# The first token sum of the block products: three VectorE sums and a low half per row block, given to GpSimd

**Trace summary.** How to read it: one execution, slowest core, us unless ns; L and a number is a source line. 1 busy time by engine, 2 the same in 40 slices (tenths; PEclk the granted TensorE clock), 3 DMA queues, 4 the chain that set the end, 5 groups by cost and what they waited for, 6 DMA issues and landing times.

```text
span 1277.2 us, 20394 instructions
## 1 busy us (share of the span) xinstructions
PE 1235.0 (97%) x7958; PEld 1095.2 (86%) x7958; DVE 702.8 (55%) x1456; ACT 509.5 (40%) x1120; POOL 121.6 (10%) x205
## 2 busy tenths in 40 slices
PE   6999999999999999999989999999999999999998
PEld 5788889988778887788978889888999999999877
DVE  5672435555884223437774343433776654556796
ACT  5552323444674234335653244333334332201430
POOL 0000000000113000000001100000000000467100
PEclk9999999999999999999989999999999999999999
DMA  8432111110005421101121241244524259542233
GB/s 266 152 128 91 33 50 55 34 34 17 24 7 159 161 102 53 33 11 40 52 83 59 62 138 47 74 161 135 177 69 124 82 178 337 195 142 91 71 96 114
DMA packets 106578, 125.73 MB, mean 98 GB/s; under 512 B 10227, under 2 KB 76851, under 8 KB 106099
## 3 DMA queue, kind: packets, MB, share of 16 engines
q1 hardware_dynamic: 91570, 99.39, 24.5%
q10 hardware_dynamic: 11808, 13.37, 3.0%
q0 software_dynamic: 3104, 11.67, 2.5%
HBM read 94.92 MB, written 29.49 MB: 97 GB/s over the span
## 4 chain that ended last, share of the span: by engine, by line
PE 87%; DVE 8%; ACT 3%; issue 2%; DMA 0%; ACTq 0%; DVEq 0%
PE heavy L1096 12%; PE heavy L1098 12%; PE heavy L1097 12%; PE heavy L1122 6%; PE heavy L1124 6%; PE heavy L1123 6%; PE scores L1221 3%; PE attended L1246 2%; PE scores L1602 2%; PE scores L1604 2%; PE scores L1603 2%; PE heavy L1602 1%; PE heavy L1603 1%; PE heavy L1604 1%; PE transposed L1235 1%
## 5 line engine op out<-in xcount | busy, mean ns | idle before, releaser
L1096 PE MATMUL heavy<-h_hi,rc_hi 128*128 128x364 f32 (+1 forms) x456 | 155.4, 341 | 0.0
L1097 PE MATMUL heavy<-h_lo,rc_hi 128*128 128x364 f32 (+1 forms) x456 | 149.7, 328 | 0.0
L1098 PE MATMUL heavy<-h_hi,rc_lo 128*128 128x364 f32 (+1 forms) x456 | 149.7, 328 | 0.0
L1724 ACT ACTIVATE arena<-heavy 128x364 f32<-128x364 f32 (+1 forms) x78 | 36.7, 471 | 148.1 <-PE heavy L1098 142.4
L1096 PE MATMUL heavy<-h_hi,rp_hi 128*128 128x364 f32 (+1 forms) x264 | 89.7, 340 | 2.8 <-ACT arena L1724 2.8
L1096 PEld LDWEIGHTS heavy<-h_hi,rc_hi 128*128 128x128 f32 x456 | 86.1, 189 | 4.6 <-issue 3.6
L824 POOL TENSOR_TENSOR merged<-merged,arena 128x364 f32<-128x364 f32 (+1 forms) x48 | 66.3, 1382 | 220.3 <-DVE arena L2318 218.4
L1098 PE MATMUL heavy<-h_hi,rp_lo 128*128 128x364 f32 (+1 forms) x264 | 87.3, 331 | 0.0
L1097 PE MATMUL heavy<-h_lo,rp_hi 128*128 128x364 f32 (+1 forms) x264 | 87.2, 330 | 0.0
L1097 PEld LDWEIGHTS heavy<-h_lo,rc_hi 128*128 128x128 f32 x456 | 86.0, 189 | 0.0
L1098 PEld LDWEIGHTS heavy<-h_hi,rc_lo 128*128 128x128 f32 x456 | 85.8, 188 | 0.0
(11 more groups left out here) (564 smaller groups left out, 3334.7 us busy)
## 6 DMA issues: line engine op xcount, KB each, us to landing
arena<-kept_tanh SPq DMA_DIRECT2D x24, 544.0 KB, 4.4
rc_whole<-w_in SPq DMA_DIRECT2D x19, 512.0 KB, 4.0
ru_whole<-w_branch SPq DMA_DIRECT2D x24, 256.0 KB, 3.1
rp_whole<-w_in SPq DMA_DIRECT2D x11, 512.0 KB, 4.2
kept_tanh<-arena ACTq DMA_DIRECT2D x40, 136.0 KB, 1.8
out<-arena POOLq DMA_DIRECT2D x20, 256.0 KB, 2.3
gw_whole<-w_in SPq DMA_DIRECT2D x10, 512.0 KB, 5.2
kept_tanh<-arena ACTq DMA_DIRECT2D x28, 182.0 KB, 1.9
```

What stands on the lines that cost most here:

```text
L1096: nc.tensor.matmul(out, a_hi, b_hi, start=(x == 0), stop=False)
L1097: nc.tensor.matmul(out, a_hi, b_lo, start=False, stop=False)
L1098: end = nc.tensor.matmul(out, a_lo, b_hi, start=False, stop=(x == len(terms) - 1))
```

**Starting point.**

- time, median of 3 runs (lowest to highest): 1278.82 us (1277.62 to 1279.86)
- the profiled execution: time / span: 1279.01 us / 1277.2 us
- busy: PE, DVE, ACT, POOL: 1235.0 (97%), 702.8 (55%), 509.5 (40%), 121.6 us (10%)
- the chain that ended last, by engine: PE 87%, DVE 8%, ACT 3%, issue 2%
- 745 to 885 us (memory attention): PE, DVE, ACT, POOL busy: 135.54, 54.83, 52.85, 0.00 of 140 us
- DVE `gt_whole` sums in that stretch, 12 of 128x544: about 715 ns each
- DVE low half `gt_lo`, 128x544: about 717 ns each
- POOL additions `merged`, 128x364, 48 of them (from about 1140 us): mean 1382 ns
- DVE 128x1024 subtraction beside POOL's additions (1151.41 us): 1.22 us
- DVE 128x1024 subtraction `rp_lo` with POOL idle (796.17 us): 1.23 us

**Task.**

```python
h = rmsnorm(x, norm_x)
proj = h @ w_in                     # (T, 1024) @ (1024, 7696)
(aq, ak, av, az, gq, gk, gv, gz, gr, mq, mz, gl) = jnp.split(proj, ...)
...
# M) cross-attention into 256 memory tokens
mq = rmsnorm(mq.reshape(B, T, M_HEADS, M_DIM), g_qm)
s = jnp.einsum('bthd,bmhd->bhtm', mq, mem_k) * (M_DIM ** -0.5)
p = jax.nn.softmax(s, axis=-1)
om = jnp.einsum('bhtm,bmhd->bthd', p, mem_v)
um = (om.reshape(B, T, M_WIDTH) * jax.nn.silu(mz)) @ w_branch[2]
...
g_a, g_b, g_m = jnp.split(gl, N_BRANCH, axis=-1)     # 3 x 1024 columns of merge gates
merged = jax.nn.sigmoid(g_a) * ua + jax.nn.sigmoid(g_b) * ub + jax.nn.sigmoid(g_m) * um
y = x + merged @ w_o
```

**Change tried.** The three sums of each of the four row blocks, and the four low halves of this token sum, are taken out of VectorE's program and put into GpSimd's, behind its last store of the gate path and a wait for the last product of stage Q. ScalarE's rounding stays where it is. VectorE waits for the four low halves before its work of stage G.

```diff
@@ GpSimd's program
             keep_gate_path(PT)
+
+            hv_wait_full(pool, STAGE["Q"][-1])
+            halves = {(k, right): [v[:, k, HALF:T] if right else v[:, k, 0:HALF] for v in (h_hi.bitcast(F32), h_lo.bitcast(F32))]
+                      for k in range(4) for right in range(2)}
+            for k in range(4):
+                whole = GT[1][2][:, k, :]
+                settle(pool.tensor_tensor(out=whole, in0=halves[k, 1][0], in1=halves[k, 0][0], op=ALU.subtract))
+                settle(pool.tensor_tensor(out=whole, in0=whole, in1=halves[k, 1][1], op=ALU.add))
+                pool.tensor_tensor(out=whole, in0=whole, in1=halves[k, 0][1], op=ALU.subtract).then_inc(s_made, 1)
+            for k in range(4):
+                pool.wait_ge(t_high, k + 1)
+                pool.tensor_tensor(out=GT[1][1][:, k, :], in0=GT[1][2][:, k, :], in1=GT[1][0][:, k, :].bitcast(F32),
+                                   op=ALU.subtract).then_inc(t_split, 1)
 
             pool.wait_ge(tr_free, TRN["mo", 1] + 1)
@@ VectorE's program, prompt steps
                 m_tail(i)
-                half_made(1, i // 3, i % 3)
@@ sample steps
                     m_page_evict(b + 2)
-                if b < 4:
-                    half_made(1, (PT + b) // 3, (PT + b) % 3)
-                else:
-                    half_low(1, b - 4)
                 if b == 5:
                     m_sample_tail(0)
@@ before stage G's sums
+            dve.wait_ge(t_split, 4)
             for x, n in enumerate(STAGE["G"]):
```

**Predicted.** TensorE was taken to bound the memory attention, busy 135.5 of 140 us. From 1278.8 us, 0.8 and 0.6 us were subtracted, giving 1277.4 us, range 1275.8 to 1279.2.

**Outcome.** New time over old: 1.0059, so slower.

The changed kernel took 1284.92 us (median of 5 runs, 1284.24 to 1286.21) against 1277.62 us for the kernel before in the same comparison (5 runs, 1272.88 to 1279.86): ratio 1.0059, 95% interval 1.0038 to 1.0080. A second comparison gave 1284.60 against 1279.44 us, ratio 1.0042 (1.0029 to 1.0055). The change made the kernel slower by 0.4 to 0.6%.

What follows compares the result with a forecast made beforehand.

Steps and rivals of the forecast that it cites:

- VectorE's 1.22 us subtraction: Near the end of the kernel: it was no longer beside GpSimd's additions; no time was put on it.
- The way to a slower kernel: Memory attention: GpSimd's traffic slows softmax operations by half, 0.6 us more in three or four steps, about 1280.8 us; slower 0.05.
- The GpSimd time: GpSimd's 12 sums of 544 columns: about 2.1 to 2.8 us each, from about 745 us, all done by 780.
- three times 0.27 us: After every second prompt step, a sum before the softmax weights delays TensorE's transposes; three such steps give back 0.8 us.
- 0.6 us at the first sample step: The sum at 825.83 us delays the key copy TensorE waits for; without it 0.6 us come back.

**Why the prediction was wrong.**

The change moved twelve sums and four low halves of 128 x 544 elements from VectorE to GpSimd. The kernel was predicted at 1277.4 us, in a range of 1275.8 to 1279.2, and took 1284.9 us against 1277.6 before (ratio 1.0059, 1.0038 to 1.0080; 1.0042 when it was compared again).

**The main cause.** While GpSimd runs a sum that reads SBUF, VectorE's operation with two SBUF inputs, or its scaling of an SBUF tile by a per-partition factor, stands still until that sum is over, if it starts behind it. Started in one unbroken row of 17.6 us, 739.22 to 756.82 us, the twelve sums met the four operations that make the first step's softmax weights: 4.74 us instead of 1.14. TensorE, which had one gate product to cover the softmax, waited 3.96 us instead of 1.33 and then ran at 1.2 instead of 2.4 GHz for a while (granted clock of 745 to 760 us: 0.89 for 1.00). Matmul by matmul, the slower subtraction cost 1.2 us and the slower weights 4.3 us (2.6 of waiting, 1.7 of lower clock), and 1.6 us came back afterwards, which leaves 3.9. With each of the sixteen GpSimd operations held back until VectorE had finished one more step's weights, the kernel took 1275.69 us against 1279.30 for the kernel before (ratio 0.9982, 0.9961 to 1.0003). With the sums started after the first step's weights, the second step's took 4.80 us and the kernel 1283.48. With only the first step's weights made by ScalarE, which is not held up (1.70 us for the four, beside the same sums), it took 1278.64.

The Trainium skill, in "SBUF — State Buffer", section "Who interferes with whom", says this as a rule: VectorE and GpSimd share one pair of SBUF ports, a VectorE instruction with two SBUF inputs contends with a GpSimd instruction that reads SBUF, VectorE's two-port modes (open to `tensor_scalar`) contend with GpSimd too, `tensor_reduce` never does, and "Issue order, not op shape, decides who blocks". The traces agree: 2.41 for 1.23 us with two SBUF inputs, 4.74 for 1.14 us for the scalings (in which mode they ran, no run shows), 1.21 for 1.22 us for the maximum, and the order as told next.

**The step that failed** was the sentence that VectorE's 1.22 us subtraction was no longer beside GpSimd's additions near the end of the kernel, read as a sign that VectorE is not slowed. VectorE's subtraction had started at 1151.41 us and GpSimd's addition at 1151.57, so there VectorE was first and GpSimd was the one that waited: its addition took 1.88 us. Additions beside which VectorE ran nothing took 0.96 to 0.98 us, and those begun 0.16 us behind a VectorE subtraction of 0.68 us took 1.35:

```profile
1147.58 0.96 POOL L824 TENSOR_TENSOR merged<-merged,arena 128x360 f32<-128x360 f32 x1 [0.98 <-DVE arena L2318]
1149.58 1.35 POOL L824 TENSOR_TENSOR merged<-merged,arena 128x364 f32<-128x364 f32 x1 [1.04 <-DVE arena L2318]
```

The row was evidence of contention, and was taken for evidence against it. The other order, GpSimd first, is rare in that stage, but the same trace of the kernel before has it 32 us later:

```profile
1183.46 0.98 POOL L824 TENSOR_TENSOR merged<-merged,arena 128x364 f32<-128x364 f32 x1 [1.02 <-DVE arena L2318]
```

```profile
1183.64 1.34 DVE L2247 TENSOR_TENSOR oa_lo<-merged,oa_hi 128x512 fp32r<-128x512 f32 x1 [0.26 <-ACT oa_hi L2181]
```

VectorE's subtraction of 512 columns, 0.68 us in most places, took 1.34 us there and ended 0.54 us behind GpSimd's addition. So the cost could have been read before the change was made.

**The way to a slower kernel was named but sized wrongly.** It was put at softmax operations half as long again, 0.6 us in three or four steps, 1280.8 us, with a chance of 0.05. (Added to the forecast 1277.4 us that is 1279.2 to 1279.8; 1280.8 leaves out the gain of 1.4 us.) Instead one step's were four times as long, once. A proportional slowdown was assumed where the engines take turns: what counts is how many VectorE operations meet a sum, not their length. Three of the four weights operations, 0.35 us alone, took 1.41 to 1.49 us each, as each waited out most of a 1.34 us sum. That the gap would also bring the lower clock, 1.7 us, stood in no term.

**The GpSimd time was mis-sized too, harmlessly.** 2.1 to 2.8 us were predicted for a sum of 544 columns, scaled from additions of 364 columns at 1.4 to 1.9 us, which contained waiting (0.97 us undisturbed); a sum takes 1.34 us undisturbed. The sums began at 739 us and not 745, and were over at 757. No result of theirs came late: with the low halves alone on GpSimd the kernel took 1279.38 us against 1279.30.

**What was right.** The gain was forecast as three times 0.27 us, where a sum on VectorE had stood before the weights, and 0.6 us at the first sample step, 1.4 us in all. Laid over the kernel before, the changed kernel gains 0.32, 0.34 and 0.33 us around the three places (758, 779 and 800 us) and 0.49 at the first sample step; the kernel with paced sums gains 1.38 us over the whole stretch. That term was sound, and smaller than the one left out.

**What lies ahead of the changed part.** In the first comparison's profile 2.38 of the 6.32 us lie ahead of the changed part, as more time at the lower clock near 260 and 578 us; in the repetition's profile 1.63 of 8.21. The profile with paced sums had none of it there. Such stretches also vary among the runs of the kernel before (1272.4 to 1281.7 us in one comparison of 24 runs). From there on the change cost 3.9 us in one profile and 6.6 in the other, where one more small VectorE operation was held and TensorE waited 5.4 us instead of 3.96. The second comparison's 5.2 us, with more runs (12 against 17, after 5 against 5), is the better measure. Whether the changed kernel has the early stretches more often, and why it would, stays open.

**What to carry to other kernels.**

Before work goes to an idle GpSimd, list what VectorE does at that time on the path: operations with two SBUF inputs and scalings of SBUF tiles wait out a GpSimd operation that reads SBUF, and each short one can meet another of them. Where the moved work has slack, let each of its operations wait for the end of VectorE's critical group, so that it runs in a gap; here that turned a loss of about 5 us into none. An overlap that looks free in a trace is evidence only for the order of starts that it shows.

**What had not been expected of the hardware.**

- A VectorE scaling of four columns (`nmx`), 0.17 us alone, took 1.38 us behind a GpSimd sum that started in the same 0.01 us, while the reciprocal of four columns (0.18 us) and the maximum over 1024 PSUM columns (1.21 us) ran beside such sums at full speed. The kind of operation decides, not its size.
- The multiplication of the gates in the memory attention, which has one PSUM and one SBUF input, was not delayed: 0.68 us at 755.61 us with sums all around it in the kernel whose sums began after the first weights.
- A single wait of 3.96 us of TensorE was followed by a stretch of half clock (the scores took 3.35 us for 1.89, about 1.7 us lost with the transposes), and one of 5.4 us by a longer one: the granted clock of 745 to 760 us was 0.89 in the first case and 0.77 in the second. Behind waits of 1.33 and 2.14 us at the same place the scores took 1.89 us.
- A wait for the other engine shows in a trace as a longer instruction, not as idle time before it. GpSimd's 48 merge additions of 364 or 360 columns have a mean of 1.38 us, more than its sum of 544 columns undisturbed (1.34 us); with nothing of VectorE beside them they take 0.97 us.
